# Modulation split by token half, attention outputs handed on by half of the heads, scores in three fp32r products, and both high-input products first in fresh tiles

## The edit

1. The mixer's modulation is split by token half. In layer 0 the context half is made during the gated embedding's projection (`pg`), into a buffer of its own; the spread of the context's norm moves to `fpost1`. In layer 1 the latent half comes first, q starts on it, and the context half is made during q.
2. Scores are three fp32r products on high and low parts of q and k. GpSimd makes these parts: more work in `rotate`, and two more subtractions for each pair of layer 1 heads.
3. Attention outputs go on in halves: heads 0 to 3 are scaled, transposed and split, then the output projection starts, and heads 4 to 7 follow inside its first steps. In layer 1 the first half is transposed at the end of the loop.
4. The first layer 1 scores and their maximum lie inside the last steps of v.
5. In fresh first tiles both high-input products of four feature tiles run first, and then the four low-input ones. Filler is cut in several places.

```diff
+CTX_TILES = (range(0, 3), range(3, 6), range(6, KT))
# GpSimd
                 pool.wait_ge(bank_free, QP0 + 3 * (head // 2) + 2 + 2)
...
-                nc.gpsimd.tensor_copy(qkr[:, hh, :, SEQ:NT], qk[:, :, hd, SEQ:NT]).then_inc(S("qkr_ready"), 1)
+                nc.gpsimd.tensor_copy(qkh[:, hh, :, SEQ:NT], qk[:, :, hd, SEQ:NT]).then_inc(S("ctx_high"), 1)
+                pool.wait_ge(S("ctx_high"), head + 1)
+                nc.gpsimd.tensor_tensor(qkl[:, hh, :, SEQ:NT], qk[:, :, hd, SEQ:NT], qkh[:, hh, :, SEQ:NT].bitcast(F32),
+                                        ALU.subtract)
...
+                nc.gpsimd.tensor_copy(qkh[:, hh, :, 0:SEQ], qkr[:, hh, :, 0:SEQ]).then_inc(S("lat_high"), 1)
+                pool.wait_ge(S("lat_high"), head + 1)
+                nc.gpsimd.tensor_tensor(qkl[:, hh, :, 0:SEQ], qkr[:, hh, :, 0:SEQ], qkh[:, hh, :, 0:SEQ].bitcast(F32),
+                                        ALU.subtract).then_inc(S("qkr_ready"), 1)
...
+                    for c, src in parts:
+                        nc.gpsimd.tensor_copy(qks[:, b, c], src).then_inc(S("qks_high"), 1)
+                    pool.wait_ge(S("qks_high"), i * 4 + (2 * b + 2))
+                    for c, src in parts:
+                        ins = nc.gpsimd.tensor_tensor(qksl[:, b, c], src, qks[:, b, c].bitcast(F32), ALU.subtract)
# TensorE: fresh tiles in features
+                                if fresh and o == 0 and pair == 0 and ph.name != "out" and fresh[0] == "xl_ready":
+                                    _, n0, each = fresh
+                                    to = tile_bank(pair, o, n, wide)
+                                    for k in range(k0, k0 + HALF):
+                                        pe.wait_ge(S("xh_ready"), n0 + each * (k + 1))
+                                        nc.tensor.matmul(to, wh[:, slot, k - k0, c], a[:, k, 0:n], start=k == 0, stop=False,
+                                                         skip_group_check=True)
+                                        nc.tensor.matmul(to, wl[:, slot, k - k0, c], a[:, k, 0:n], start=False, stop=False,
+                                                         skip_group_check=True)
+                                    for k in range(k0, k0 + HALF):
+                                        pe.wait_ge(S("xl_ready"), n0 + each * (k + 1))
+                                        mm = nc.tensor.matmul(to, wh[:, slot, k - k0, c], b[:, k, 0:n], start=False,
+                                                              stop=k == ktiles - 1, skip_group_check=True)
+                                    continue
...
-            norm_sum("fpost1", SEQ, waiting=(8, 3, 24))
+            norm_sum("fpost1", SEQ, waiting=(8, 3, 14))
...
-                norm_sum(f"m{l}", NT if l else SEQ, waiting=(6 if l else 1, 3, 26))
+                norm_sum(f"m{l}", NT if l else SEQ, waiting=(6 if l else 1, 3, 6))
                 if l == 1:
-                    features(PH["q1"], n, fresh=("xl_ready", XL_COUNT["m1"] - 2 * KT, 2), wide=True)
+                    features(PH["q1"], n, fresh=("xl_ready", XL_COUNT["m1"] - 2 * KT, 1), wide=True)
+                    pe.wait_ge(S("xl_ready"), XL_COUNT["m1"])
                     features(PH["k1"], NT)
...
+                        for queries, keys, to in blocks:
+                            for term, (q_, k_) in enumerate(((qkh, qkh), (qkh, qkl), (qkl, qkh))):
+                                for m in range(2):
+                                    rows = slice(64 * m, 64 * m + 64)
+                                    mm = nc.tensor.matmul(ps[:, b + m, to], q_[rows, hh, 0, queries], k_[rows, hh, 1, keys],
+                                                          start=term == 0, stop=term == 2, skip_group_check=True)
...
-                    keep_busy(14, 4)
-                    pe.wait_ge(S("ol_ready"), 8)
+                    turn_out(0)
+                    keep_busy(6, 0)
+                    pe.wait_ge(S("ol_ready"), 4)
+                    within = {(0, 1): lambda: turn_out(1), (1, 0): lambda: pe.wait_ge(S("ol_ready"), 8)}
...
+                    def first_scores():
+                        pe.wait_ge(bank_free, PH["wo1"].pair0 + 1)
+                        nscores(0, 0)
...
-                    keep_busy(16, 4)
-                    pe.wait_ge(S("nol_ready"), 4)
-                features(PH[f"wo{l}"], n)
-                norm_sum(f"f{l}", n, waiting=(10, 3, 13) if l else (6, 3, 26))
+                    tokens(PH["v1"], 4, first_scores)
                     steps(pe, KT // 2, 4, 3, step)
                     pe.wait_ge(S("no_taken"), 2 + NA_H)
...
+                    turn_out(1)
+                    pe.wait_ge(S("nol_ready"), 2)
+                    within = {(1, 0): lambda: pe.wait_ge(S("nol_ready"), 4)}
+                features(PH[f"wo{l}"], n, within=within)
+                norm_sum(f"f{l}", n, waiting=(10, 3, 6) if l else (6, 3, 14))
# VectorE
+            def modulate_part(l, c, tiles, lows, to):
...
+                modulate_part(0, 1, CTX_TILES[p] if p < 3 else (), CTX_TILES[p - 1] if p else (), yc)
...
-                modulate(l, 0, NT)
+                modulate_part(l, 0, range(KT), [None, None] + list(range(KT)), y[:, :, 0:SEQ])
...
+                    for b in range(2):
+                        heads = slice(4 * b, 4 * b + 4)
+                        for t in range(4):
+                            o_ = qk[:, 0, heads, t * P:t * P + P]
+                            V.tensor_tensor(o_, o_, ort[:, t, heads].unsqueeze(2).to_broadcast([P, 4, P]), ALU.mult)\
+                                .then_inc(S("da_scaled"), 1)
+                        for t in range(4):
+                            dve.wait_ge(S("oh_ready"), 4 * b + t + 1)
+                            x_ = (slice(None), heads, slice(t * P, t * P + P))
+                            V.scalar_tensor_tensor(xl[x_], ps[:, 4 + t, :].rearrange("p (a b) -> p a b", a=4),
+                                                   par_ap("subln"), xh[x_].bitcast(F32), ALU.mult, ALU.subtract)\
+                                .then_inc(S("ol_ready"), 1)
```

More of the change, by code:

```diff
@@ L241, in build @@
         rope = r.take("rope", [P, 2, SEQ])
+        qkl_at = r.o
         qkr = r.take("qkr", [P, 2, 2, NT])
-        rtmp = r.take("rtmp", [P, 2, 2, SEQ])
+        qkl = at("qkl", [P, 2, 2, NT], qkl_at, F32R)
+        qkh = r.take("qkh", [P, 2, 2, NT], F32R)
         e2 = r.take("e2", [P, 2, 2, 512])
@@ L257, in build @@
         pt1 = r.take("pt1", [P, 2, 4, P])
-        sm1 = r.take("sm1", [P, 4, 8])
-        qks = r.take("qks", [P, 2, SEQ + NT])
+        sm1 = at("sm1", [P, 4, 8], rstd_at)
+        qks = r.take("qks", [P, 2, SEQ + NT], F32R)
+        qksl = r.take("qksl", [P, 2, SEQ + NT], F32R)
         o1 = at("o1", [P, 2, D], y_at)
@@ L685, in split_shifted, with split_part @@
                                              bias=mod[:, l, section(l, shift) + k, c:c + 1]).then_inc(S("xh_ready"), 1)
+            def split_part(count0, l, c, tiles, src):
+                for k in tiles:
+                    act.wait_ge(S("xr_ready"), count0 + k + 1)
+                    nc.scalar.activation(xh[:, k, c * SEQ:c * SEQ + SEQ], src[:, k, :], ACT.Identity,
+                                         bias=mod[:, l, section(l, 0) + k, c:c + 1]).then_inc(S("xh_ready"), 1)
             act.sem_inc(S("ne_ready"), 4)
@@ L840, in _ @@
                 else:
-                    for name in ("q1", "k1", "v1"):
+                    high_step(PH["q1"], 0, 0)
+                    for k in range(KT):
+                        split_part(6 * KT, 1, 1, (k,), y[:, :, SEQ:NT])
+                        if k in (2, 5):
+                            u_ = 2 * PH["q1"].step0 + 4 + k // 3
+                            high(u_, u_ // SLOTS + 1, u_ % SLOTS)
+                    for j in range(2, PH["q1"].steps):
+                        high_step(PH["q1"], 0, j)
+                    for name in ("k1", "v1"):
                         stream_only(PH[name])
@@ L911, in nprobs, with out_high @@
                                 .then_inc(S("npt_ready"), 1)
-                    act.wait_ge(bank_free, PH["wo1"].pair0 + 2)
-                    def step(i, w):
-                        if live(i, w - 2, KT // 2, 4):
+                    def out_high(b):
+                        for t in range(2):
+                            act.wait_ge(S("no_t"), 2 * b + t + 1)
+                            nc.scalar.activation(xh[:, 4 * b:4 * b + 4, t * P:t * P + P].rearrange("p a (r c) -> p a r c", c=64),
+                                                 ps[:, t + 2 * b, :].rearrange("p (a r c) -> p a r c", a=4, c=64)[:, :, :, ::-1],
+                                                 ACT.Copy).then_inc(S("oh_ready"), 1)
+                    def step(i, w):
+                        first = isinstance(i, int) and i == 0
+                        if isinstance(i, int) and i == KT // 2 and w == 0:
+                            out_high(0)
+                        if first and w == 1:
```

(77 more changed lines are left out.)

116 lines of the change are left out of this document (60 added, 56 removed).

## What the kernel has to compute

```python
for i in range(2):
    xn = modulate(rmsnorm_2(h, norm_mix[i]), sh_m, sc_m)      # 256 latent tokens
    xc = modulate(rmsnorm_2(hc, norm_mix[i]), csh_m, csc_m)   # 256 context tokens
    if i == 0:
        y, yc = diff_attention(xn, xc, ...)           # 8 heads of 2 x 64
    else:
        y, yc = neighbourhood_attention(xn, xc, ...)  # 16 heads of 64, plus a bias
    h = h + g_m * y
    h = h + g_f * swiglu(modulate(rmsnorm_2(h, norm_ffn[i]), sh_f, sc_f), ...)
    if not last:
        hc = ...                                      # the same for the context
# in either attention: s = q k^T / 8;  p = softmax(s);  o = p v;  y = o @ wo
```

## The kernel as it stood

| | before |
|---|---|
| time, median of 3 | 1497.43 us |
| profiled execution, its own time | 1496.47 us |
| its span | 1494.7 us |
| PE busy | 1430.7 us (96%) |
| DVE busy | 689.5 us (46%) |
| ACT busy | 608.9 us (41%) |
| POOL busy | 810.2 us (54%) |
| granted clock, whole run | 0.976 |
| filler matmuls (line 1006) | x386, 57.5 us |
| PE waits for the first layer 1 scores, on ACT e and on DVE v | 3.1 and 1.4 us |
| granted clock 403 to 420 us, 612 to 634 us, 1068 to 1080 us | 0.89, 0.92, 0.72 |

### Its profile

How to read it: one execution, slowest core, us unless ns; L and a number is a source line. 1 busy time by engine, 2 the same in 40 slices (tenths; PEclk the granted TensorE clock), 3 DMA queues, 4 the chain that set the end, 5 groups by cost and what they waited for, 6 DMA issues and landing times.

```text
span 1494.7 us, 26231 instructions
## 1 busy us (share of the span) xinstructions
PE 1430.7 (96%) x9304; PEld 1273.1 (85%) x9304; DVE 689.5 (46%) x1309; ACT 608.9 (41%) x971; POOL 810.2 (54%) x386
## 2 busy tenths in 40 slices
PE   7998999999999999799999999999899899999998
PEld 6998999999887787587788888888789778899997
DVE  5884555656534545726556565432414273311111
ACT  6446544544424444624332232322321255444452
POOL 4775588798353454141534444544364122588895
PEclk8999899999999999999999999999999999999999
DMA  7643477785322222022565555553293001355563
GB/s 291 226 139 140 142 274 271 285 302 172 117 90 78 73 71 85 1 85 74 193 210 179 196 186 209 186 182 126 70 251 106 28 15 42 129 181 182 182 204 105
DMA packets 82167, 227.22 MB, mean 152 GB/s; under 512 B 23872, under 2 KB 29248, under 8 KB 81856
## 3 DMA queue, kind: packets, MB, share of 16 engines
q1 hardware_dynamic: 81664, 224.91, 44.2%
q10 hardware_dynamic: 448, 1.57, 0.5%
HBM read 222.26 MB, written 1.05 MB: 149 GB/s over the span
## 4 chain that ended last, share of the span: by engine, by line
PE 54%; issue 21%; POOL 18%; DVE 3%; ACT 1%; SPq 1%; POOLq 0%; DMA 0%; DVEq 0%; ACTq 0%
POOL wl L497 16%; PE ps L955 15%; PE ps L956 14%; PE ps L957 14%; PE ps L1020 1%; PE ps L998 1%; PE ps L997 1%; PE ps L996 1%; PE ps L1269 1%; PE ps L1193 1%; PE ps L1283 1%; PE ps L1219 1%; PE ps L1261 1%; DVE y L1360 1%; SPq L385 1%
## 5 line engine op out<-in xcount | busy, mean ns | idle before, releaser
L497 POOL TENSOR_TENSOR wl<-raw,wh 128x1024 fp32r<-128x1024 f32 x310 | 742.5, 2415 | 579.7 <-ACT wh L583 579.4
L955 PE MATMUL ps<-xh,wh 128*128 128x256 f32 (+1 forms) x1728 | 564.2, 326 | 20.4 <-POOL wl L497 7.4
L956 PE MATMUL ps<-xl,wh 128*128 128x256 f32 (+1 forms) x1728 | 557.3, 323 | 0.0
L957 PE MATMUL ps<-xh,wl 128*128 128x256 f32 (+1 forms) x1728 | 557.2, 322 | 0.0
L583 ACT ACTIVATE wh<-raw 128x1024 fp32r<-128x1024 f32 x310 | 319.1, 1054 | 301.2 <-PE ps L957 199.8
L955 PEld LDWEIGHTS ps<-xh,wh 128*128 128x128 f32 x1728 | 332.6, 192 | 60.1 <-POOL wl L497 13.7
L957 PEld LDWEIGHTS ps<-xh,wl 128*128 128x128 f32 x1728 | 332.5, 192 | 24.5
L956 PEld LDWEIGHTS ps<-xl,wh 128*128 128x128 f32 x1728 | 332.9, 193 | 22.5
L955 PE MATMUL ps<-fh,wh 128*128 128x256 f32 (+1 forms) x528 | 168.7, 320 | 1.7 <-POOL wl L497 1.7
L957 PE MATMUL ps<-fh,wl 128*128 128x256 f32 (+1 forms) x528 | 169.1, 320 | 0.0
L956 PE MATMUL ps<-fl,wh 128*128 128x256 f32 (+1 forms) x528 | 169.0, 320 | 0.0
(11 more groups left out here) (200 smaller groups left out, 1645.4 us busy)
## 6 DMA issues: line engine op xcount, KB each, us to landing
raw<-wall SPq DMA_DIRECT2D x310, 512.0 KB, 3.6
ada_late<-wada SPq DMA_DIRECT2D x56, 512.0 KB, 3.5
ada<-wada SPq DMA_DIRECT2D x40, 512.0 KB, 3.8
bias<-rpb SPq DMA_DIRECT2D x16, 256.0 KB, 6.6
h<-xin SPq DMA_DIRECT2D x2, 1024.0 KB, 7.1
sww<-qk SPq DMA_DIRECT2D x32, 64.0 KB, 2.0
csb<-cond SPq DMA_DIRECT2D x1, 1024.0 KB, 7.9
sw<-u ACTq DMA_DIRECT2D x2, 512.0 KB, 6.8
```

The costliest lines, as they stand in the source:

```text
L497: nc.gpsimd.tensor_tensor(wl[:, slot, :, :], raw[:, slot, :, :], wh[:, slot, :, :].bitcast(F32), ALU.subtract).then_inc(lo_ready, 1)
L955: nc.tensor.matmul(o, wa, xa, start=start, stop=False, skip_group_check=True)
L956: nc.tensor.matmul(o, wa, xb, start=False, stop=False, skip_group_check=True)
L957: return nc.tensor.matmul(o, wb, xa, start=False, stop=stop, skip_group_check=True)
```

## Timing with the edit

Change in run time: -0.46%.

The kernel after takes 1487.52 us (median of 20 runs, 1483.77 to 1490.81), against 1493.68 us for the kernel before in 20 runs (1485.39 to 1498.44). The ratio is 0.9954, with a 95% interval of 0.9941 to 0.9967: faster by about 7 us (0.5%), where the prediction had 28 (it starts from a median of 3 runs, which is 3.7 us above that of the 20). In the experiments, which ran on other occasions, each ratio is to its own runs of the kernel before.

What follows compares the result with a forecast made beforehand. TensorE, 96% busy with filler, was taken to bound the kernel, with gains only from its waits and filler at openings and its attention work. Terms summed to 34 us, less 5 for shared limits: 1469 us, range 1453 to 1485.

Steps and rivals of the forecast that it cites:

- 5 us off for shared limits: Taken off the 34 us sum, since openings share limits with the weight stream and GpSimd's added work delays some scores.
- context modulation moved out of the layer 0 mixer costs nothing where it lands: Gated embedding's projection: the sum had 0 us for this stage, though it takes over the context half's pieces.
- q of layer 1 starts on the latent half: Layer 1 mixer opening: same code as layer 0 and q needs only the latent half, minus 6 us.
- The layer 0 mixer: Layer 0 mixer opening: halving VectorE's 13.6 us of pieces takes 6.8 us out, partly covered by matmuls, counted as 5.
- High-input products first: Six stage openings: tiles run ahead of the low parts, about half a us each, 3 us together.
- Scores in fp32r: Attention score steps: three paired products need about 0.75 us, not 1.05; 0.28 a step left, 4.5 us over 16 steps.
- the slower end of 1.3 us a step: Attention scores: six products do not overlap by row halves and take 1.3 us instead of 1.05.
- the two waits at the first layer 1 scores: First layer 1 scores placed inside v: removes waits of 3.1 and 1.4 us, minus 4 us.
- Later steps of layer 0's attention: Layer 0 attention after the woven steps: paced by VectorE, gain nothing.
- The hand-over by halves of the heads: Before the output projections: half the heads need half of VectorE's 10.0 us, minus 4.5 in layer 0; layer 1's tail, minus 3.
- The woven steps: Layer 0 attention: the cheaper fp32r scores gain 4 us over the 12 woven steps.
- the strongest way to a slower end: Score products do not overlap, GpSimd's parts come late, less filler drops the clock to 1.2 GHz at openings: together 1515 us.

## Looking back

### Why the prediction was wrong

**The main cause.** The change gave about half of its gain back in two new stalls. One is in the gated embedding's projection, which took over the context's modulation. The other is in the weight queue of layer 1, where the load of a mask still waited for the context. With both repaired, and nothing else changed, the kernel took 1478.6 us where the changed kernel takes 1487.5, 9 us less. The prediction of 1469 us had these stalls nowhere in its sum; its 5 us off for shared limits were for delays of this kind but named neither, and were too few. The stalls are not the whole miss. With both repaired, the kernel is 16 us below its own runs of the kernel before by the medians, and 20 us by the ratio of 0.9869, where the forecast was 28. The rest are terms that were sized too large and one stage that grew, below.

**The step that failed first: context modulation moved out of the layer 0 mixer costs nothing where it lands.** The sum had the gain in the mixer and no term for the stage that takes the work, and gave no reason. It landed in the gated embedding's projection, and that stage grew from 33.0 to 37.9 us. Two things made it longer. ScalarE splits three context tiles before it makes the next weight highs, which start 4.5 us later; TensorE waits 2.1 us and then runs 3.4 us at 1.2 GHz. And VectorE's low pieces, each with two tensors in SBUF, are held while GpSimd makes a weight low: 0.89 us each against 0.48 us with GpSimd idle. With ScalarE's weight highs put ahead of the context splits, and nothing else, the kernel took 1488.5 us and the stage even 39.8 us, since the pieces then met more GpSimd work and took 1.40 us each. With the low pieces moved as well, behind VectorE's last product of the stage where GpSimd is idle, they took 0.48 us, the stage 34.0 us and the kernel 1483.5 us. This pair of edits is shown to remove the stall. The move alone was not run, and it also takes the pieces from ahead of VectorE's products, so the share of the hold by itself stays open.

The Trainium skill, in "SBUF — State Buffer", section "Who interferes with whom", says that a VectorE instruction with two SBUF inputs contends with a GpSimd instruction that reads SBUF. It says that a VectorE instruction with at most one SBUF input, outside the two-port modes, doesn't. It calls the pair of ports that the two engines share an exclusive lock. This case's traces agree: low pieces took 2.63 and 2.23 us beside GpSimd instructions of about 2.4 us and ended 0.28 us behind them, and the scaled pieces between them, which read one tensor from SBUF and one from PSUM, took 0.47 us.

**The second step that failed: q of layer 1 starts on the latent half, minus 6 us.** From the norm's spread to the end of v it took 2.6 us more. A mask of 128 KB is loaded from the same queue as the weights and waits for the last context piece, so no weight was asked for during 10 us, and TensorE stood still for 2.7 us. With this load issued after the latent half, the stretch took 120.7 us where it had 125.7, and the kernel 1483.0 us. Even then the gain over the 123.2 us before is 2.4 us, or 3.3 without the 0.9 us of scores that now lie in it. Part of this can be clock: TensorE was at 1.2 GHz for 3.4 us there, and for 6.8 us before. The 6 us was close to the full halving of VectorE's work, but in the kernel before TensorE had stood only 3.4 us in waits for low pieces there; the rest was covered by matmuls that ran meanwhile.

**The layer 0 mixer, minus 5 us: 2.1 us.** The same size error. VectorE's work there did halve, from 13.6 to 7.4 us, but TensorE had waited for only a part of it: its first projection matmul comes 2.5 us behind the spread and not 5.3, and behind it there were two gaps of 0.6 us before. Against that the clock now stays at 1.2 GHz until 414.5 us, 4.7 us into the projection; before, it was back at 2.4 GHz 1.1 us ahead of the first matmul. Filler restored to the old counts moved this stage by only 0.3 us, since the filler itself then stands there.

**High-input products first, minus 3 us: nothing that could be measured.** With the order put back the kernel took the same 1487.5 us, and the last opening with its FFN took 199.6 us either way. The opening ends when the fifth weight unit is ready. Its high part stands on ScalarE behind all eight splits and a table load of 1.28 us, and its low part takes GpSimd 2.4 us more. TensorE waited 1.9 us for the weight low after, 1.7 before, and 1.7 with the order put back, so what the order saves ends in the same wait. This is read at the last opening; at layer 1's q the clock differed and the order's effect isn't told apart.

**Scores in fp32r, 0.28 us a step: 0.16.** The products do overlap on the two halves of the rows, so the slower end of 1.3 us a step, six products one behind another, didn't come. In the kernel after the scores hold TensorE for 0.89 us, against 1.06 before, and the whole step takes 3.65 us against 3.81. The first pair takes 0.33 us from start to start, the next 0.23, the last 0.33, together 0.89 where I had 0.75. (The 0.28 doesn't come out of the prediction's own terms either: 1.05 less 0.75 is 0.30, and less 0.16 and 0.55 for the copy of pt it is 0.34; the copy's first half took 0.60.) The 0.16 is 2.6 us over 16 steps and not 4.5. Of the two waits at the first layer 1 scores, 3.1 and 1.4 us, 2.1 and 0.4 us are left, so 2.0 us of the 4 came. The rest of this stage's spread is mostly clock: it took 66.9 us in this profile with 9.2 us at 1.2 GHz, and 64.5 us in four test kernels that didn't touch this loop and had 3.4 us; the kernel before had 5.3. So its gain is 4.1 to 6.5 us of 8.5.

**Later steps of layer 0's attention, no change: plus 2.8 us.** They were VectorE's, as I said, and so open to the same hold. GpSimd now makes the high and low parts of q and k there. The timeline of VectorE in the kernel after, and of GpSimd beside it:

```profile
599.69 1.23 DVE L1768 SCALAR_TENSOR_TENSOR sm<-sm,lam 128x1 f32<-128x1 f32 x1
600.96 1.17 DVE L1771 SCALAR_TENSOR_TENSOR e<-e,sm 128x512 f32<-128x512 f32 x1
602.05 1.35 DVE L1782 SCALAR_TENSOR_TENSOR osq<-qk 128x128 f32<-128x128 f32 x1
```

```profile
599.64 1.26 POOL L565 TENSOR_TENSOR qkr<-qkr,sww 128x512 f32<-128x512 f32 x1
...
601.66 1.59 POOL L570 TENSOR_TENSOR qkl<-qkr,qkh 128x512 fp32r<-128x512 f32 x1
```

One number per partition (L1768) takes 1.23 us, until GpSimd's instruction ends. With GpSimd idle, in the kernel before, it takes 0.22 us:

```profile
610.13 0.22 DVE L1666 SCALAR_TENSOR_TENSOR sm<-sm,lam 128x1 f32<-128x1 f32 x1
```

TensorE waits 3.7 us for the product at 600.96 us:

```profile
602.27 1.09 PE L1270 MATMUL ps<-ident,e 128*128 128x128 f32 x4 [3.69 <-DVE e L1771]
```

Its clock is then at 1.2 GHz from 602.2 to 609.0 us, where the kernel before had 2.4 GHz throughout and no wait over 2.0 us. From 592 to 622 us TensorE's waits add up to 9.8 us against 8.3, so 1.5 of the 2.8 us is waiting, and the rest is likely work at the lower clock. This reading is argued from the trace; no run tried it.

**What was right.** The hand-over by halves of the heads: minus 4.5 us summed, 4.6 measured in layer 0, and 3 and 3.0 in layer 1. Of the 10.0 us of VectorE's work that stood before the layer 0 output projection, 5.1 us are left there, and the second half runs under the first matmuls. The woven steps gave 3.6 us of 4. The price for less filler, part of the strongest way to a slower end, didn't show in the time: with the filler restored the kernel took 1487.8 us.

### What to carry to other kernels

Work that is moved off the critical stage is not free where it lands: list what the host stage runs on each in-order engine and queue, put the moved piece behind what feeds the bottleneck, and check which other engine holds it up there. When a producer is split so that its consumer may start early, look for every other wait on the full count; here a mask load in the weight queue kept the old one. And take a halved producer at the idle time that it caused, read from the bottleneck's waits, and not at half of its busy time.

### What the runs showed of the hardware that I had not expected

A VectorE instruction of one number per partition took 1.23 us beside a GpSimd tensor operation, against 0.22 us alone. What counted was how much of GpSimd's instruction was left: 1.21 us there, and 2.35 us for a low piece of 128x256 that took 2.63 us. A stall of 2.1 us of TensorE in the gated embedding's projection had 3.4 us at 1.2 GHz behind it. With 93 filler matmuls put back (386 against 293) the mean granted clock went from 0.971 to 0.975 in the profiled executions, and the time didn't move.
